# Two-layer hybrid decoder step: the head projections of latent attention in three rounded products

## The chip, the cores and the metric

The kernel runs on one core of a Trainium2 chip. The metric is the device time of one execution in microseconds (us), here the median of three runs. The engines are TensorE (PE in the rows; PEld is its weight load), VectorE (DVE), ScalarE (ACT), GpSimd (POOL) and SyncE (SP, in the rows SPq, which issues DMA transfers). SBUF is the on-chip memory with 128 partitions; PSUM holds the banks into which TensorE writes.

## The reference

Two decoder layers run over a prompt of 1040 tokens (16 meta tokens and 1024) and a sample group of 8 sequences with 4 tokens each, 1072 tokens in all. Layer 0 mixes tokens with latent attention, layer 1 with RWKV-7; each is followed by a dense squared-ReLU MLP. Only layer 0's attention matters here:

```
a    = rmsnorm(h) @ w_qkv_a              # 1024 -> 384 + 256 + 64
c_q  = rmsnorm(a[:, :384]); c_kv = rmsnorm(a[:, 384:640]); k_pe = rope(a[:, 640:])
q    = (c_q @ w_q_b)                     # 8 heads x (128 + 64)
w_kv_b: 256 -> 8 heads x (128 key columns + 128 value columns)
scores = q_nope . (c_kv @ w_uk) + rope(q_pe) . k_pe ; causal softmax ; weighted values ; @ w_o
```

All inputs and outputs are 32-bit floats. The outputs are the tokens of both groups, the new latents and rotary keys, and the RWKV states. The past latents of the sample group lie in pages that a page table names.

## The kernel before

**Data.** Tokens lie along the free axis: `hT` (128 x 8 x 1072) is the hidden state, `nT` its norm, `cq` (3 x 1072) and `ckv` (2 x 1072) the normed latents. The 1072 tokens are worked on in three `PIECES` of 384, 384 and 304 columns. A big scratch array `arena` holds everything else; names are places in it that are used again from stage to stage.

**Number formats.** A matmul on F32 operands is the exact one. A matmul on rounded operands (type fp32r) takes fewer bits. Where the kernel already uses *three rounded products* it writes x = x_hi + x_lo with x_hi the rounded value (made by ScalarE) and x_lo the rest (made by VectorE by subtraction) and adds x_hi w_hi, x_lo w_hi and x_hi w_lo in one bank. The scores and the MLPs do this already; the projections of the heads don't.

**Order of a stage.** Each engine has its own instruction stream. Two rings of four PSUM banks connect them: ring a (`BA`, drained by ScalarE) and ring v (`BV`, drained by VectorE). TensorE may fill a bank only when the one four fills earlier in that ring is drained. Between stages all engines wait for each other (`meet`).

**Latents.** TensorE projects `nT` (function `down`), sums squares, and turns the normed latents into rows (`ctok`), one bank for each of 11 tiles, which ScalarE copies out (L2283). VectorE norms `ckv` and then `cq` piece by piece (`norm_piece`, L3036 and L3039). SP loads the first pair's weights once `down` is finished (`load_pair(0)`).

**Heads.** The 8 heads go in 4 pairs; a loop does three pairs and the fourth stands behind it (`two_heads`). For each of the two heads of a pair, TensorE turns the key weights into `wukT`, then goes through ten query tiles of 104 rows in the order `Q_ORDER`: `scores(q)` into ring v; `value_rows` for n = 0, 2 and 3 into ring a; `sample_queries` at n = 3; `turn_probs(n - 2)`; `values` for two query tiles. VectorE takes the scores, adds the causal mask and finds the maxima (L3139 to L3149) and scales the probabilities by the inverse sum (L3156, L3159). ScalarE does the exponential (L2403) and copies banks of ring a. After the ten tiles there are three more steps n = 10, 11, 12 (the *tail*). In head 0's tail, `project(1, p)` computes query and key of head 1. In head 1's tail the *next* pair's work is done: `raw_queries` (the rotary part of both heads' queries), `rotated` (the matmul with `rot`), `project(0, p)`. ScalarE rounds these banks (L2364), VectorE makes the rests (L3123), and `split_rotated` (L3126) splits the rotated half.

**Weights of a pair.** `load_pair(i)` (L1733) issues four loads on SP: the query weights `wq`, twice the 64 rotary columns `wqp`, and the key/value weights `wkv`. SP also copies the cache pages that the page table names into `past_scratch`: `gather(first, n)` is a loop of n turns with two DMAs each (L1753). The order in SP's stream is:

```
for i in range(1, H // 2):
    gather((i - 1) * 32, 32)
    sp.wait_ge(wkv_used, i)
    load_pair(i)
gather(96, 32)
```

`wkv_used` is raised by TensorE after `sample_queries` of head 1. TensorE waits for the four loads (`wq_s`) at the head of `raw_queries`.

**Behind the heads.** The sample group attends to its past pages (loaded by SP, `load_seq`), then `added(0, ...)` multiplies with the output weights in four `QUARTERS` of the tokens and VectorE adds into `hT` (`adds`, L3051).

Of the kernel before, what the change touches and what calls it, by code (L numbers as in the profile page):

```python
# [14 lines left out]
ALU = mybir.AluOpType  # L15
# [83 lines left out]

HEADS_AT = {"q_hi": 31328, "q_lo": 31328 + T, "k_hi": 31328 + 2 * T, "k_lo": 31328 + 3 * T, "k2_hi": 37696, "k2_lo": 37696 + T}  # L100
# [116 lines left out]
def program(nc, A, O):  # L217
    ctx = ExitStack()
    with ctx:
# [52 lines left out]
        q2 = [exact(f"q2_{hh}", hh * T, T) for hh in range(2)]  # L272
        with ExitStack() as place:
# [42 lines left out]
        oT = m(KT, T)  # L316
        cq = m(3, T)
        ckv = m(2, T)
        kraw = m(T)
        kfull = m(T)  # L320
        qlat = m(3, DB, H * DS)
        wqp = m(512)[:, 0:384].rearrange("p (k n) -> p k n", k=3)
# [6 lines left out]
        n2(NQ, KVL + ROPE)  # L329
# [9 lines left out]
        wq = m2(3, 384)  # L339
        wkv = m2(2, 512)  # L340
# [157 lines left out]

        def mixtab(rows, at, n):
# [56 lines left out]
        wq_s, wq_used, wkv_used = sem("w_q_loaded"), sem("w_q_used"), sem("w_kv_used")  # L556
# [85 lines left out]
        def _(pe):  # L642
# [4 lines left out]
            wq_t, wkv_t, prob_t = Tally(wq_s), Tally(wkv_used), Tally(prob_s)  # L647
# [149 lines left out]
            def project(hh, p, when):  # L797
                at, w = PIECES[p]
                product(rv, lambda j: wq[:, j, hh * 192:hh * 192 + NOPE], lambda j: cq[:, j, at:at + w], 3, w=w)
                product(rv, lambda j: wkv[:, j, hh * 256:hh * 256 + NOPE], lambda j: ckv[:, j, at:at + w], 2, w=w)  # L800
                mark["projected"][when, hh, p] = rv.filled.n

            def two_heads(last):
                when = "last" if last else "loop"
                for hh in range(2):
# [3 lines left out]
                    ra.done(ins)  # L809

                    def value_rows(t0, n):
                        b = ra.bank()
                        for t in range(n):
                            for k in range(2):
                                ins = mm(b[0:QT, t * VH:(t + 1) * VH], ckv[:, k, (t0 + t) * QT:(t0 + t + 1) * QT],
                                         wkv[:, k, hh * 256 + NOPE:(hh + 1) * 256], k == 0, k == 1)
                        ra.done(ins)

                    def sample_queries():
# [7 lines left out]
                        if hh == 1:  # L827
# [39 lines left out]
                    for n in range(NQ + 3):  # L867
# [23 lines left out]
            raw_queries()  # L891
            rotated(0)
            for p in range(3):
                project(0, p, "first")
            split_t = [Tally(turned_s), Tally(second_s)]
            with pe.Fori(0, H // 2 - 1) as i:
# [5 lines left out]
                wq_t.enter(i, 64)  # L902
# [7 lines left out]
                wq_t.leave(H // 2 - 1)  # L910
# [778 lines left out]
        def _(sp):  # L1689
# [36 lines left out]

            lat_p = O["lat_p"][0, 0].rearrange("(t p) n -> p t n", p=QT)
# [2314 lines left out]
```

## Time and profile before

| | us |
|---|---|
| median of 3 runs (3303.43 to 3308.81) | 3307.88 |
| the profiled execution | 3305.95 |
| its span, first to last instruction | 3304.1 |
| TensorE busy / VectorE / ScalarE / GpSimd | 3176.3 / 1840.6 / 1333.0 / 1204.4 |
| stage of the heads, roughly | 142 to 541 |
| mean granted clock of TensorE | 0.991 |

"Busy" counts the time in which an engine executes; for TensorE this isn't the time at its peak. In the rows, `[1.50 <-X]` behind an instruction is the idle time of its engine just before it and what ended that time. The granted clock is given as a share of full speed.

### The profile page before, as it was taken

How to read it: one execution, taken by the hardware profiler on the slowest of the kernel's cores; microseconds unless marked ns; L12 is line 12 of the kernel's file. 1: busy time of each engine (PE TensorE's matmuls, PEld its weight loads, DVE VectorE, ACT ScalarE, POOL GpSimd, SP SyncE). 2: the span in 40 equal slices, each digit the busy share in tenths (PEclk: the TensorE clock that was granted, in tenths of full speed). 3: DMA queues.
4: the chain of work that ended last, by engine and by line, in shares of the span. 5: the costliest groups of instructions: out<-in, count | busy, mean ns of one | idle time of the engine just before them, and what ended most of it. 6: DMA issues, size and time to landing. Idle time of an engine off the chain costs nothing.

```text
span 3304.1 us, 69890 instructions
## 1 busy us (share of the span) xinstructions
PE 3176.3 (96%) x25744; PEld 2883.2 (87%) x25744; DVE 1840.6 (56%) x3139; ACT 1333.0 (40%) x2785; POOL 1204.4 (36%) x841
## 2 busy tenths in 40 slices
PE   8999999999999999999999999999999999999998
PEld 6688887687999999997999887877788899999998
DVE  3466663216544478757303377777734644457885
ACT  2244445512444533322213365566521354443332
POOL 0000000010766777731222222223213276677771
PEclk9999999999999999999999999999989999999999
DMA  3122224500444544432213201110152155454442
GB/s 112 43 79 66 69 74 147 179 13 20 151 157 157 184 133 142 133 109 69 90 53 114 99 14 34 33 40 27 31 170 51 46 164 157 157 184 141 140 141 77
DMA packets 306260, 330.39 MB, mean 100 GB/s; under 512 B 54350, under 2 KB 287745, under 8 KB 305954
## 3 DMA queue, kind: packets, MB, share of 16 engines
q1 hardware_dynamic: 300178, 308.64, 29.4%
q0 software_dynamic: 5904, 19.21, 1.8%
q8 instruction: 132, 2.16, 0.3%
q14 instruction: 46, 0.38, 0.0%
HBM read 232.05 MB, written 116.16 MB: 105 GB/s over the span
## 4 chain that ended last, share of the span: by engine, by line
PE 71%; DVE 8%; issue 6%; POOL 5%; PEld 3%; ACT 3%; SPq 2%; DMA 1%; DVEq 0%; POOLq 0%; PEldq 0%; ACTq 0%
PE bank L650 67%; PE bank L658 4%; PEld bank L650 3%; POOL wloA L2066 2%; POOL arena L2066 2%; DVE arena L3579 1%; SPq L1753 1%; DVE hT L3650 1%; POOL wloS L2066 1%; POOL table L2066 1%; SPq L1694 0%; SPq L1748 0%; DVE arena L3039 0%; DVE fb L3284 0%; DVE arena L3596 0%
## 5 line engine op out<-in xcount | busy, mean ns | idle before, releaser
L650 PE MATMUL bank<-arena 128*32 128x128 f32 (+18 forms) x7390 | 949.5, 317 | 37.5 <-DVE hT L3650 12.9
L650 PEld LDWEIGHTS bank<-arena 128*128 128x128 f32 (+9 forms) x7390 | 737.1, 166 | 223.0 <-issue 37.5
L2283 ACT COPY arena<-bank 128x512 f32<-128x512 f32 (+14 forms) x527 | 235.0, 484 | 627.8 <-PE bank L650 427.9
L2066 POOL TENSOR_TENSOR arena<-arena 128x512 f32<-128x512 f32 x120 | 164.9, 1374 | 605.0 <-PE bank L650 376.6
L2506 ACT ACTIVATE whiS<-arena 128x512 fp32r<-128x512 f32 x180 | 112.9, 627 | 406.8 <-POOL arena L2066 391.1
L2066 POOL TENSOR_TENSOR wloA<-arena,whiA 128x512 fp32r<-128x512 f32 x180 | 261.6, 1469 | 13.2 <-ACT whiA L2503 13.2
L2066 POOL TENSOR_TENSOR wloS<-arena,whiS 128x512 fp32r<-128x512 f32 x180 | 239.6, 1345 | 49.1 <-ACT whiS L2506 49.1
L3445 DVE TENSOR_TENSOR hT<-hT,bank 128x536 f32<-128x536 f32 x280 | 197.4, 706 | 80.6 <-PE bank L650 80.1
L658 PE MATMUL bank<-table,arena 128*128 128x128 f32 (+5 forms) x1422 | 181.4, 269 | 29.6 <-DVE arena L3159 13.1
L650 PE MATMUL bank<-hiT,whiS 128*128 128x268 f32 x768 | 199.2, 288 | 6.5 <-DVE loT L3284 3.7
L3289 DVE TENSOR_TENSOR arena<-std,bank 128x268 f32<-128x268 f32 x192 | 80.3, 431 | 219.2 <-PE bank L650 207.6
L658 PEld LDWEIGHTS bank<-table,arena 128*128 128x128 f32 (+5 forms) x1422 | 146.5, 135 | 55.4 <-issue 40.7
L3051 DVE TENSOR_TENSOR hT<-hT,bank 128x268 f32<-128x268 f32 (+2 forms) x112 | 52.2, 472 | 221.6 <-PE bank L650 221.1
L2059 POOL TENSOR_TENSOR q<-arena,q 64x1072 fp32r<-64x1072 f32 x4 | 9.8, 2461 | 440.8 <-ACT q L2371 440.8
L3386 DVE TENSOR_TENSOR arena<-arena 128x268 f32<-128x268 f32 x224 | 139.4, 662 | 41.4 <-ACT arena L2544 39.5
L650 PEld LDWEIGHTS bank<-hiT,whiS 128*128 128x128 f32 x768 | 145.7, 190 | 7.6 <-DVE loT L3284 4.4
L3530 DVE SCALAR_TENSOR_TENSOR x_mix<-arena,prm 128x384 f32<-128x384 f32 (+1 forms) x72 | 45.5, 704 | 169.3 <-PEq L1148 169.0
L2136 POOL TENSOR_TENSOR w_lo<-arena,w_hi 128x2048 fp32r<-128x2048 f32 x12 | 56.8, 4736 | 215.7 <-ACT w_hi L2681 215.7
L650 PE MATMUL bank<-hi,whiA 128*128 128x268 f32 x512 | 132.2, 287 | 3.3 <-DVE fb L3284 3.3
L650 PE MATMUL bank<-loT,whiS 128*128 128x268 f32 x512 | 132.2, 287 | 0.0
L650 PE MATMUL bank<-fb,whiS 128*128 128x268 f32 x512 | 131.8, 287 | 0.0
L650 PE MATMUL bank<-fb,whiA 128*128 128x268 f32 x512 | 131.6, 286 | 0.0
(320 smaller groups left out, 8533.1 us busy)
## 6 DMA issues: line engine op xcount, KB each, us to landing
u_scratch<-arena SPq DMA_DIRECT2D x480, 134.0 KB, 1.9
arena<-in_ffn_w_up SPq DMA_DIRECT2D x64, 512.0 KB, 4.1
arena<-u_scratch SPq DMA_DIRECT2D x56, 536.0 KB, 5.1
arena<-in_ffn_w_down SPq DMA_DIRECT2D x112, 256.0 KB, 4.2
arena<-u_scratch SPq DMA_DIRECT2D x56, 402.0 KB, 5.8
arena<-past_scratch SPq DMA_DIRECT2D x32, 640.0 KB, 7.0
past_scratch<-in_cache_kv_latent SPq DMA_DIRECT2D x128, 128.0 KB, 2.4
past_scratch<-in_cache_k_rope SPq DMA_DIRECT2D x128, 32.0 KB, 2.2
```

The costliest lines, as they stand in the source:

```text
L650: return pe.matmul(out, lhsT, rhs, start=first, stop=last, skip_group_check=group)
L658: return pe.transpose(out, src, ident[0:rows, 0:rows])
L1753: sp.dma_start(dst, src).then_inc(gather_s, 16)
L2066: return pool.tensor_tensor(out, a, b, op)
L2136: pool.tensor_tensor(w_lo[par][:, :, :], w_raw[par][:, :, :], w_hi[par][:, :, :].bitcast(F32), ALU.subtract).then_inc(wlo_s, 1)
L2283: lane.do(act.copy(dst, b if view is None else view(b)), ring.drained)
L2506: ins = act.activation(hi[name][:, :, :], s2t if name == "S2" else lo32[name], ACT.Copy)
L3051: lane.do(dve.tensor_tensor(hT[:, k, at:at + w], hT[:, k, at:at + w], b[:, 0:w], ALU.add), ring.drained)
L3289: dve.tensor_tensor(out, to, (BV, BA)[s][CHAIN[i]][:, 0:TS], ALU.add).then_inc(to_dve_b[layer].sem, 1)
L3386: dve.tensor_tensor(f.us[q, s], f.us[a, s], f.us[b, s], op).then_inc(diff_b[layer].sem, 1)
L3445: ins = dve.tensor_tensor(to[i], to[i], made, ALU.add)
L3530: ins = dve.scalar_tensor_tensor(out=x_mix[:, k, at:at + w], in0=DX[:, k, at:at + w], scalar=prm[:, k, R_MU + row:R_MU + row + 1], in1=nT[ ...
```

## The change

The projections of the heads (raw rotary queries, query and key of each head) are computed as three rounded products. For that:

- `cq`, `ckv` and the weights `wq`, `wqp` and the key half of `wkv` get a rounded and a rest tile. The rounded ones of `cq`, `ckv`, the key weights and a third of `wq` lie in the place of `hT`. So `hT` is written to DRAM after the tokens are in (`early_put`) and read back in four quarters behind the pages of the sample stage.
- ScalarE rounds and VectorE makes the rests of the latents piece by piece in the latent stage, where the pieces are ready. Those of the first pair's weights are made around the meeting of the engines; those of the next pair's in head 1, ScalarE at n = 1 and VectorE at n = 3.
- The value columns of `wkv` are copied (`w_value`) and the value rows use the copy, in F32 as before.
- The raw weights of the pairs 1 to 3 get places of their own. TensorE raises `wkv_used` already after head 1's turn of the key weights in the loop.
- TensorE waits for the rests (`lo_s`) instead of the loads; ScalarE waits for the loads (`wq_s`).

The diff, cut to its core (lines are indented less than in the file; tile places, loop bookkeeping and the imports of names are left out):

```diff
...
+    cq_lo, wqp_hi, wq_lo = [exact(name, LATENTS_AT[at], 3, n) for name, at, n in (("cq_lo", "cq", T), ("wqp_hi", "wqp", P), ("wq_lo", "wq", 384))]
...
-    wq_s, wq_used, wkv_used = sem("w_q_loaded"), sem("w_q_used"), sem("w_kv_used")
+    wq_s, lo_s, wkv_used = sem("w_q_loaded"), sem("latents_and_weights_split"), sem("w_kv_used")
+    early_put, hidden_back = sem("normed_hidden_stored"), [(tile_s[0], 32), (tile_s[1], 16), (tile_s[2], 16), (tile_s[3], 48)]
...
-        def raw_queries():
-            wq_t.expect(64)
-            pe.wait_ge(wq_s, wq_t.value())
-            for at, w in PIECES:
-                product(rv, lambda j: wqp[:, j, :], lambda j: cq[:, j, at:at + w], 3, w=w)
+        def projection(w_hi, w_lo, x_hi, x_lo, n, w):
+            b = rv.bank()
+            for k in range(n):
+                mm(b[:, 0:w], w_hi(k), x_hi(k), k == 0, False)
+                mm(b[:, 0:w], w_hi(k), x_lo(k), False, False)
+            for k in range(n):
+                ins = mm(b[:, 0:w], w_lo(k), x_hi(k), False, k == n - 1)
+            rv.done(ins)
+        def raw_queries(*split):
+            for (at, w), n in zip(PIECES, split):
+                lo_t.expect(n)
+                pe.wait_ge(lo_s, lo_t.value())
+                projection(lambda j: wqp_hi[:, j, :], lambda j: wqp_lo[j],
+                           lambda j: cq_hi[:, j, at:at + w], lambda j: cq_lo[:, j, at:at + w], 3, w)
...
             at, w = PIECES[p]
-            product(rv, lambda j: wq[:, j, hh * 192:hh * 192 + NOPE], lambda j: cq[:, j, at:at + w], 3, w=w)
-            product(rv, lambda j: wkv[:, j, hh * 256:hh * 256 + NOPE], lambda j: ckv[:, j, at:at + w], 2, w=w)
+            projection(lambda j: wq_hi[j][:, hh * 192:hh * 192 + NOPE], lambda j: wq_lo[:, j, hh * 192:hh * 192 + NOPE],
+                       lambda j: cq_hi[:, j, at:at + w], lambda j: cq_lo[:, j, at:at + w], 3, w)
+            projection(lambda j: wkn_hi[:, 2 * j + hh, :], lambda j: wkn_lo[:, 2 * j + hh, :],
+                       lambda j: ckv_hi[:, j, at:at + w], lambda j: ckv_lo[:, j, at:at + w], 2, w)
...
                 ra.done(ins)
+                if hh == 1:
+                    wkv_t.add(pe.drain())
...
                             ins = mm(b[0:QT, t * VH:(t + 1) * VH], ckv[:, k, (t0 + t) * QT:(t0 + t + 1) * QT],
-                                     wkv[:, k, hh * 256 + NOPE:(hh + 1) * 256], k == 0, k == 1)
+                                     w_value[:, 2 * k + hh, :], k == 0, k == 1)
...
                     ra.done(ins)
-                    if hh == 1:
+                    if last and hh == 1:
...
                         if n == NQ:
-                            raw_queries()
+                            raw_queries(5, 0, 0)
...
-        raw_queries()
+        raw_queries(6, 1, 1)
         rotated(0)
+        lo_t.expect(3)
+        pe.wait_ge(lo_s, lo_t.value())
...
+        sp.wait_ge(a_drained, 10)
+        sp.wait_ge(v_drained, 10)
+        sp.dma_start(h_d[:, :], hx[:, :]).then_inc(early_put, 16)
...
         def load_pair(i):
-            load(wq, wqd[:, :, bass.ds(i * 384, 384)], wq_t)
+            place = min(i, 1)
+            load(raw_q[place], wqd[:, :, bass.ds(i * 384, 384)], wq_t)
             for hh in range(2):
-                load(wqp[:, :, hh * ROPE:(hh + 1) * ROPE], wqd[:, :, bass.ds(i * 384 + hh * 192 + NOPE, ROPE)], wq_t)
+                load(raw_qp[place][:, :, hh * ROPE:(hh + 1) * ROPE], wqd[:, :, bass.ds(i * 384 + hh * 192 + NOPE, ROPE)], wq_t)
...
             sp.wait_ge(wkv_used, i)
+            if i == 1:
+                sp.wait_ge(out_s, out_t.n)
...
+        def load_hidden(q):
+            s, l = QUARTERS[q]
+            at = l * TH + s * TS
+            sp.dma_start(hT[:, :, at:at + TS],
+                         h_d.rearrange("p (k t) -> p k t", k=KT)[:, :, at:at + TS]).then_inc(hidden_back[q][0], 16)
+        sp.wait_ge(early_put, 16)
+        load_hidden(0)
...
             load(wo[half], w[:, 3 * half:3 + 5 * half, :], wo_t)
+        for q in (1, 2, 3):
+            load_hidden(q)
...
         for pair in range(H // 2):
-            pool.wait_ge(round_s, 14 * pair + 2)
+            pool.wait_ge(round_s, 18 * pair + 12)
...
-        def take_queries(p):
+        def take_queries(p, behind_first=None):
...
                 take(cq[:, k, at:at + w], P, w)
+                if k == 0 and behind_first is not None:
+                    behind_first()
...
-        take_queries(2)
+        def rounded(dst, src):
+            act.activation(dst, src, ACT.Copy).then_inc(round_s, 1)
+        def round_wq(place):
+            rounded(wq_hi_01[:, :, :], raw_q[place][:, 0:2, :])
+            rounded(wq_hi_2, raw_q[place][:, 2, :])
+        def round_cq(p):
+            at, w = PIECES[p]
+            act.wait_ge(norm_s, 7 + p)
+            rounded(cq_hi[:, :, at:at + w], cq[:, :, at:at + w])
+        act.wait_ge(early_put, 16)
+        for at, w in PIECES:
+            rounded(ckv_hi[:, :, at:at + w], ckv[:, :, at:at + w])
+        take_queries(2, lambda: round_cq(0))
...
+        wq_t = Tally(wq_s)
+        wq_t.expect(64)
...
+            if t == 4:
+                act.wait_ge(wq_s, wq_t.value())
+                rounded(wqp_hi[:, :, :], raw_qp[0])
...
+        round_cq(1)
...
+        round_cq(2)
+        rounded(wkn_hi, kv_part(wkv, 0))
+        round_wq(0)
+        act.copy(w_value, kv_part(wkv, 1))
...
                         turn(n - 2)
+                    if hh == 1 and not last and n == 1:
+                        wq_t.expect(64)
+                        act.wait_ge(wq_s, wq_t.value())
+                        rounded(wqp_hi[:, :, :], raw_qp[1])
+                        round_wq(1)
+                        rounded(wkn_hi, kv_part(wkv, 0))
+                    if hh == 1 and not last and n == 4:
+                        act.copy(w_value, kv_part(wkv, 1))
...
+        round_t, lo_t = Tally(round_s), Tally(lo_s)
+        def rest(out, raw, hi):
+            return lane.do(dve.tensor_tensor(out, raw, hi.bitcast(F32), ALU.subtract), lo_t)
+        def rounded():
+            round_t.expect()
+            dve.wait_ge(round_s, round_t.value())
+        def split_wqp(place):
+            rounded()
+            rest(wqp_lo_01[:, :, :], raw_qp[place][:, 0:2, :], wqp_hi[:, 0:2, :])
+            rest(wqp_lo_2[:, :], raw_qp[place][:, 2, :], wqp_hi[:, 2, :])
+        def split_wq(place):
+            rounded()
+            rest(wq_lo[:, 0:2, :], raw_q[place][:, 0:2, :], wq_hi_01[:, :, :])
+            rounded()
+            rest(wq_lo[:, 2, :], raw_q[place][:, 2, :], wq_hi_2)
+        def split_cq(p):
+            at, w = PIECES[p]
+            rounded()
+            rest(cq_lo[:, :, at:at + w], cq[:, :, at:at + w], cq_hi[:, :, at:at + w])
...
+            if p == 0:
+                for at, w in PIECES:
+                    rounded()
+                    rest(ckv_lo[:, :, at:at + w], ckv[:, :, at:at + w], ckv_hi[:, :, at:at + w])
+                split_cq(0)
...
                         scaled(n - 1)
+                    if hh == 1 and not last and n == 3:
+                        split_wqp(1)
+                        split_wq(1)
+                        rounded()
+                        rest(wkn_lo[:, :, :], kv_part(wkv, 0), wkn_hi)
...
+        split_wqp(0)
+        split_cq(1)
+        split_cq(2)
         take_raw_queries()
+        rounded()
+        rest(wkn_lo[:, :, :], kv_part(wkv, 0), wkn_hi)
+        split_wq(0)
...
                 s, l = QUARTERS[q]
+                if layer == 0 and ks[0] == 0:
+                    dve.wait_ge(hidden_back[q][0], hidden_back[q][1] + 16)
...
```

## Rows read from the trace of the kernel before

**Rows 1.** The page, part 4: the chain that ended last, share of the span by engine.

```profile
PE 71%; DVE 8%; issue 6%; POOL 5%; PEld 3%; ACT 3%; SPq 2%; DMA 1%; DVEq 0%; POOLq 0%; PEldq 0%; ACTq 0%
```

**Rows 2.** Stretches (us, busy us by engine, clock, DMA share, GB/s): the heads.

```profile
250.00:300.00 50.00, 48.29 (x306) 41.43 (x305) 33.09 (x82) 24.53 (x57) 2.47 (x1) 1.00 0.20 57
```

**Rows 3.** Timeline of TensorE (start, us, instruction, count, idle): latents, F32.

```profile
101.91 15.64 PE L650 MATMUL bank<-arena 128*128 128x384 f32 x48
```

**Rows 4.** Timeline of TensorE: rounded products of the MLP, 128 weight columns.

```profile
902.96 0.65 PE L650 MATMUL bank<-hiT,wloS 128*128 128x268 f32 x4
903.45 0.29 PE L650 MATMUL bank<-hiT,whiS 128*128 128x268 f32 x1
```

**Rows 5.** Timeline of SP: first and last of 32 turns, second loop.

```profile
152.19 0.74 SPq L1753 DMA_DIRECT2D past_scratch<-in_cache_kv_latent  x1
...
233.37 1.49 SPq L1694 DMA_DIRECT2D arena<-in_mla_w_q_b  x3
...
236.47 0.56 SPq L1753 DMA_DIRECT2D past_scratch<-in_cache_kv_latent  x1
...
326.13 1.45 SPq L1694 DMA_DIRECT2D arena<-in_mla_w_q_b  x3
```

**Rows 6.** The chain in order of time, then timeline of TensorE: tail of pair 0.

```profile
234.90 5.10 DMA arena<-in_mla_w_kv_b
...
240.12 6.92 PE L650 MATMUL bank<-arena 128*128 128x384 f32 x26 [1.50 <-DMA arena<-in_mla_w_kv_b]
```

**Rows 7.** Timeline of ScalarE: head 1 of pair 0, up to the second exponential.

```profile
206.27 0.61 ACT L2283 COPY arena<-bank 128x208 f32 x2 [1.64 <-PE bank L650]
...
210.99 1.17 ACT L2403 ACTIVATE arena<-arena 104x1040 f32<-104x1040 f32 x1
...
214.55 1.08 ACT L2403 ACTIVATE arena<-arena 104x936 f32<-104x936 f32 x1 [2.31 <-DVE arena L3149]
...
215.62 1.67 ACT L2283 COPY arena<-bank 104x512 f32<-104x512 f32 x4
```

**Rows 8.** Timeline of ScalarE, then of VectorE: latents and start of the heads.

```profile
118.10 1.16 ACT L2308 ACTIVATE arena<-arena 128x1152 f32<-128x1152 f32 x1
...
135.69 5.83 ACT L2283 COPY arena<-bank 104x320 f32<-104x320 f32 x11
...
155.29 0.48 ACT L2364 ACTIVATE k_hi<-bank 128x384 fp32r<-128x384 f32 x1
...
140.62 1.43 DVE L3039 SCALAR_TENSOR_TENSOR arena<-arena,prm,std 128x304 f32<-128x304 f32 x3
...
148.49 1.27 DVE L3075 TENSOR_TENSOR arena<-arena 128x1072 f32<-128x1072 f32 x1
```

**Rows 9.** Timeline of TensorE, then of VectorE: head 1, n = 3.

```profile
216.96 1.03 PE L650 MATMUL bank<-arena 128*104 128x128 f32 x8
...
221.12 0.59 DVE L3144 COPY arena<-bank 104x416 f32<-104x416 f32 x1 [2.52 <-PE bank L650]
```

**Rows 10.** Timeline of TensorE: the tokens turned at the start.

```profile
15.16 5.38 PE L658 MATMUL bank<-table,arena 128*128 128x128 f32 x24 [2.62 <-DMA arena<-in_x_prompt]
...
25.96 2.54 PE L658 MATMUL bank<-table,arena 128*128 128x128 f32 x24
```

**Rows 11.** Timeline: first scores of pair 0, then last split and scores at pair 1.

```profile
160.86 0.43 PE L650 MATMUL bank<-k_hi,q_hi 128*104 128x416 f32 x1 [1.05 <-DVE k_lo L3123]
...
259.38 0.47 DVE L3123 TENSOR_TENSOR k_lo<-bank,k_hi 128x304 fp32r<-128x304 f32 x1 [0.55 <-ACT k_hi L2364]
...
260.82 0.43 PE L650 MATMUL bank<-k_hi,q_hi 128*104 128x416 f32 x1
```

**Rows 12.** Stretches: a low clock at the start.

```profile
18.00:20.00 2.00, 2.00 (x11) 2.00 (x11) 0.69 (x1) 0.86 (x2) 0.00 (x0) 0.50 1.02 348
```

**Rows 13.** Stretches: behind the input loads.

```profile
41.00:128.00 87.00, 87.00 (x289) 54.72 (x288) 32.35 (x42) 10.22 (x17) 0.00 (x0) 1.00 0.00 0
```

**Rows 14.** Timeline of TensorE: products with the output weights.

```profile
668.82 67.46 PE L650 MATMUL bank<-arena 128*128 128x268 f32 x288 [0.33 <-DVEq L630]
```

More of the change, by code:

```diff
@@ L97 @@
     at["dn_hi"] = [at["w"][2 * n] for n in (2, 3, 4, 5)]
+LATENTS_AT = {"cq": 17152, "kfull": 23584, "wqp": 25424, "wq": 28080, "wkv": 29232}
 HEADS_AT = {"q_hi": 31328, "q_lo": 31328 + T, "k_hi": 31328 + 2 * T, "k_lo": 31328 + 3 * T, "k2_hi": 37696, "k2_lo": 37696 + T}
@@ L272, in program @@
         q2 = [exact(f"q2_{hh}", hh * T, T) for hh in range(2)]
+        cq_lo, wqp_hi, wq_lo = [exact(name, LATENTS_AT[at], 3, n) for name, at, n in (("cq_lo", "cq", T), ("wqp_hi", "wqp", P), ("wq_lo", "wq", 384))]
+        wq_hi_01, wqp_lo_01 = exact("wq_hi_01", LATENTS_AT["kfull"], 2, 384), exact("wqp_lo_01", LATENTS_AT["kfull"] + 2 * 384, 2, P)
+        wqp_lo_2, wkn_lo = exact("wqp_lo_2", LATENTS_AT["wqp"] + 3 * P, P), exact("wkn_lo", LATENTS_AT["wkv"], 4, NOPE)
+        assert 2 * 384 + 2 * P <= NP
+        cq_hi, ckv_hi, ckv_lo = x_hi[:, 0:3, :], x_hi[:, 3:5, :], x_hi[:, 5:7, :]
+        wkn_hi = x_hi[:, 7, 0:4 * NOPE].rearrange("p (k n) -> p k n", k=4)
+        wq_hi_2 = x_hi[:, 7, 4 * NOPE:4 * NOPE + 384]
+        wq_hi, wqp_lo = [wq_hi_01[:, 0, :], wq_hi_01[:, 1, :], wq_hi_2], [wqp_lo_01[:, 0, :], wqp_lo_01[:, 1, :], wqp_lo_2[:, :]]
         with ExitStack() as place:
@@ L316, in program @@
         oT = m(KT, T)
+        assert m.at == LATENTS_AT["cq"]
         cq = m(3, T)
@@ L319, in program @@
         kraw = m(T)
+        assert m.at == LATENTS_AT["kfull"]
         kfull = m(T)
         qlat = m(3, DB, H * DS)
-        wqp = m(512)[:, 0:384].rearrange("p (k n) -> p k n", k=3)
+        assert m.at == LATENTS_AT["wqp"]
+        m(512)
         past_at = m.at
@@ L328, in program @@
         n2 = Carve()
-        n2(NQ, KVL + ROPE)
+        n2(2 * T)
+        wkv = n2(2, 512)
+        n2(NQ * (KVL + ROPE) - n2.at)
+        raw = [Carve(c.at + first * T) for first in (3, 6)]
+        raw_q, raw_qp = [t(3, 384) for t in raw], [t(3, P) for t in raw]
+        assert all(t.at <= c.at + first * T for t, first in zip(raw, (5, 8)))
         ctok_new = n2(KVL + ROPE)
@@ L338, in program @@
         m2 = Carve(m.at)
-        wq = m2(3, 384)
-        wkv = m2(2, 512)
+        assert m2.at == LATENTS_AT["wq"]
+        m2(3, 384)
+        assert m2.at == LATENTS_AT["wkv"]
+        m2(4, NOPE)
+        w_value = m2(4, VH)
         qpe = m2(T)
@@ L497, in heads, with kv_part @@
             return t.rearrange("p (h w) -> p h w", h=n, w=w)
+        def kv_part(t, part):
+            return t.rearrange("p k (h a n) -> p (k h) a n", h=2, a=2)[:, :, part, :]
         def mixtab(rows, at, n):
@@ L646, in _ @@
             sq_t, norm_t = Tally(sq_s), Tally(norm_s)
-            wq_t, wkv_t, prob_t = Tally(wq_s), Tally(wkv_used), Tally(prob_s)
+            lo_t, wkv_t, prob_t = Tally(lo_s), Tally(wkv_used), Tally(prob_s)
             def mm(out, lhsT, rhs, first, last, group=False):
@@ L901, in _ @@
                 prob_t.enter(i, 2 * NQ)
-                wq_t.enter(i, 64)
+                lo_t.enter(i, 5)
                 wkv_t.enter(i, 1)
@@ L909, in _ @@
                 prob_t.leave(H // 2 - 1)
-                wq_t.leave(H // 2 - 1)
+                lo_t.leave(H // 2 - 1)
                 wkv_t.leave(H // 2 - 1)
@@ L1773, in load_seq @@
                          past_d[n * NPG + 4 * piece:n * NPG + 4 * piece + 4].rearrange("n p f -> p n f"), page_t[n % 3][piece])
-            sp.wait_ge(wkv_used, H // 2)
+            sp.wait_ge(wkv_used, H // 2 + 1)
             load_seq(0, range(3))
@@ L2429, in _ @@
                 exp_t.enter(i, 2 * NQ)
+                wq_t.enter(i, 64)
                 two_heads(i, False)
+                wq_t.leave(H // 2 - 1)
                 ring.drained.leave(H // 2 - 1, "act heads")
@@ L3194, in _ @@
                 ring.drained.enter(i, HEADS_V)
-                round_t.enter(i, 14)
+                round_t.enter(i, 18)
+                lo_t.enter(i, 5)
                 lane.order.enter(i, DVE_HEADS)
@@ L3204, in _ @@
                 round_t.leave(H // 2 - 1)
+                lo_t.leave(H // 2 - 1)
             two_heads(H // 2 - 1, True)
```

1 line of the change is left out of this document (removed).

## The prediction

> **What bounds the kernel now.** I read the page first. Its chain of waits [rows 1] lies on TensorE for 71% of the span and on SP's queue for 2%, and this 2% is what decides here. Next the table by stretches: in the head stage TensorE is busy 48.29 of 50 us at a granted clock of 1.00, VectorE 33.09, ScalarE 24.53 [rows 2]. So the matmuls set the pace there, with little slack elsewhere. Then the timelines of TensorE, ScalarE and VectorE over one head pair, and last SP's own timeline and the chain in order of time. In that chain the stretch from 152 to 240 us isn't TensorE's: it runs along SP's loop that copies 32 cache pages, through the weight loads queued behind it, to TensorE, which waited 1.5 us for them at 240.12 [rows 5, 6]. The reader should see how close that was: SP gives the second pair's weights only at 233.37, when the loop is over, and they are whole at 240.
>
> **Gain on TensorE.** An F32 matmul stands in the trace as two records. 48 records of 384 columns take 15.64 us [rows 3], 0.326 us each, so one F32 product costs 0.652 us, 1.70 ns a column. A rounded product on 128x128 weights is one record: four of 268 columns start at 902.96 and the next one at 903.45 [rows 4], 0.49/(4 x 268) = 0.457 ns a column. Three of them cost 1.37. Over the 1072 tokens a weight block costs 1.82 us before and 1.47 after, 0.35 less. A head pair has 3 such blocks for the raw rotary queries and 2 x 5 for the two heads, 13, and there are 4 pairs: 52 x 0.35 = 18.2 us, if TensorE alone decided. The value rows stay in F32 with the same counts: nothing.
> A rule weighed here: the Trainium skill (FP8 and Floating Point Precision, TensorE Precision Notes) says that true FP32 makes four passes through the array. Three passes in place of four would leave a quarter of 1.82, 0.455 us a block and 23.7 us in all; the rows show the rounded products 10% dearer for each pass than that, and I go by the rows (by the page's rule, of what TensorE's own tails give, the sum below would be some 4 us lower).
>
> **Where that gain lands.** Head 0's tail (three pieces of the next head's projections, 5 blocks, 1.75 us) is TensorE bound, and VectorE's last split follows the projection with it: four times -1.75 = -7.0. Head 1's tail loses 2.8 of TensorE work (8 blocks), but VectorE's chain (raw queries, rotation, the long split of the rotated half, four splits) ends at 259.38 + 0.47 and the scores start at 260.82 [rows 11]: under 1 us of slack, and that chain gets only 1.05 from the raw queries and some 0.55 from a wait for ScalarE. I take -2.1, three times: -6.3. The last pair has no such tail.
>
> **The start of the heads.** All engines meet at about 142.1. VectorE ends its last norm then, ScalarE its 11 records of key rows at 141.5 [rows 8]; after the change it also waits, before row tile 4 (at 137.8), for the first pair's weights. These were issued as in the loop, the last about 1.5 us after the first, and landed about 5 us later: at 138.6, 0.8 us lost. It rounds 384 columns (0.48) and then cq's second piece (1152 columns, as the square of 1152 that took 1.16; both [rows 8], and sizes between them are on the line through the two). So the meeting is 0.8 + 0.5 + 1.2, less the 0.5 by which ScalarE was early: +1.95. Behind it the raw queries' products are shorter by 1.05 but wait for the splits of pieces 1 and 2: 0.2 better. Then VectorE, whose chain from the straight product (1.27 us for 1072 columns [rows 8]) to its last split decides the first scores at 160.86 [rows 11], does three more splits, of 512, 768 and 384 columns. 304 columns take 0.47 [rows 11] and 1072 take 1.27, so 1.04 ns for each column more: 0.69 + 0.95 + 0.55 = 2.2. TensorE's shorter projections (-1.75) are hidden under that chain. 1.95 - 0.2 + 2.2, and I take +3.8, between +1 (weights in time, splits interleaved) and +6.
> The splits of ckv and of cq's first piece fall into idle time of both engines before 134 us and cost nothing; if the cover were gone they would cost the 4 us of VectorE that they are.
>
> **The wait that is added.** In the first three pairs ScalarE now waits, in head 1 ahead of its second exponential, for the *next* pair's weights. Before, only TensorE waited for them, at the tail some 28 us later. The release is earlier (after head 1's turn of the key weights), but SP isn't waiting for a release: load_pair(1) stands behind 32 turns of the page loop, which run from 152.19 to 233.37, 2.53 us each [rows 5], limited by SP itself, since each turn issues two small copies. The diff leaves that order as it was. SP starts with the meeting, 1.95 later, so the weights are whole at 240.12 + 1.95 = 242.1. ScalarE then rounds 384, 768, 384 and 512 columns, 0.48 + 0.82 + 0.48 + 0.59 = 2.4, before the exponential: 244.5. Without the wait it would start at 214.55 [rows 7] + 3.8 - 1.75 = 216.6. That is 27.9 late. Queued behind it are the drain of the second group of value rows and of the turned probabilities; TensorE has four banks in that ring and stops before its third group of value rows, which ran at 216.96 [rows 9], while ScalarE's drain of the group before ended at about 216.2. With that 0.75 of slack TensorE loses 27.1. VectorE waits for the same exponential; nobody has work to put into the hole. What is given back is the 1.5 of [rows 6]: the weights are there at the tail.
> After such a hole TensorE starts slowly. Before, after two short waits for the first tokens, the same 24 transposes took 5.38 us from 15.16, with 0.50 granted from 18 to 20, and 2.54 us from 25.96 [rows 10, 12]: 2.8 dearer at the lower level (1.2 GHz against 2.4). I take +2.5, between 0 and 6.
>
> **Pairs 1 and 2.** Pair 1 begins 99.96 us after pair 0 [rows 11], so its head 1's turn was at 306.0; with +3.8 - 1.75 + 27.1 + 2.5 - 1.5 - 2.1 - 1.75 = +26.3 it comes at about 332. SP's second loop took 2.80 us a turn (236.47 to 326.13 [rows 5]); shifted by 1.95 it ends at 328, so the release decides. From the turn: drain and wake-up 0.4, four issues 1.5, landing 5.1, 7.0 us. ScalarE is at that point 6.2 us after the turn (206.0 to 212.2 [rows 7]), waits 0.8 to 1.3 and rounds for 2.4, against an idle time of 2.31: about 1 late, of which 0.75 is slack. I take +0.5 each, between 0 and 3: +1.0. VectorE's five splits there (2048 columns, 3.0 us) come before the copy at 221.12, ahead of which it idled 2.52 [rows 9]; the rest is off the chain. The later copy of the value weights falls into 4 us of idle ScalarE.
>
> **The hidden state.** hT's place is now used by the rounded latents, so 4.39 MB are written out and read back. From 41 to 128 us the DMA engines do nothing [rows 13]; at the 348 GB/s of 18 to 20 us [rows 12] that is 12.6 us there, done long before ScalarE asks at 120. Back: the first quarter is read with the last pages, the other three (3.3 MB, 9.5 us) behind the output weights. Each quarter takes TensorE 67.46/4 = 17 us of output products [rows 14], and only the first is wanted at once. Nothing; if it came late, at most the 9.5 us.
>
> **The sum** against the profiled execution (span 3304.1, its time 3305.95, 1.9 below the median of 3307.88): +3.8 - 7.0 - 6.3 - 1.5 + 27.1 + 2.5 + 1.0 = +19.6, so 3325.5. Everything after the heads is TensorE bound and moves as a block.
>
> **Rivals.**
> (a) The stall doesn't come: the weights are whole when ScalarE asks, in pair 0 as in the others. Price: the sum without 27.1 and 2.5, with +0.5: -9.5, 3296.5, faster. It decides if the load leaves SP before about 206 us. For it: the release comes earlier in the program; against it: SP's rows at 1 issue after another up to 233.
> (b) The page loop of the first pair runs at the second's 2.80 us a turn. Same code, another place in the program, and new instructions stand ahead of it: 32 x 0.27 = 8.6 more, 3334.
> (c) The three rounded products save what they say, but the start and the boundary of pairs cost more (the upper bounds: +2 and +5 there): 3332.
> (d) Part of the stall is absorbed: no clock is lost, the boundary of pairs gives its full 2.8, pairs 1 and 2 cost nothing: -2.5 - 2.1 - 1.0, 3320. That no gain at all comes from the rounding (rounded products as slow as F32 ones) is excluded by [rows 4].
>
> **Chances.** The stall with the loop at 2.53 us a turn: 0.78, own range 3318 to 3333, (c) and (d) inside or at its edges. (b) 0.10. (a) 0.06. A case between (a) and (d) that lands near no change, the stall cut to about 15 us by something I don't see: 0.06. A measurement of this kernel can tell about 0.2%, 6.6 us, from no change. So faster 0.06, same 0.06, slower 0.88. The range 3314 to 3337 leaves out (a), half of the middle case and the upper edge of (b).
>
> **What would show it.** In the trace after: one idle time of TensorE of some 27 us at about 219 to 246, ended by ScalarE, with ScalarE's ended by the DMA of the key/value weights; no DMA wait at 270; the low level after it; 13 blocks a pair at 1.47 us; first scores at 164.7; the last pair's scores free of waits. I am wrong if ScalarE's wait there is under 20 us, if load_pair(1) is issued before 230, or if the gap between the two kernels isn't already +19 to +20 where the sample stage begins.

## The result and the profile after

| | before | after |
|---|---|---|
| median | 3306.04 (5 runs, 3303.43 to 3308.81) | 3325.23 (5 runs, 3320.40 to 3330.47) |
| ratio | | 1.0057, 95% interval 1.0046 to 1.0068 |
| the profiled execution / its span | 3305.95 / 3304.1 | 3330.47 / 3328.7 |
| TensorE / VectorE / ScalarE busy | 3176.3 / 1840.6 / 1333.0 | 3172.6 / 1864.2 / 1346.1 |

The change makes the kernel 19.2 us slower; 19.6 had been forecast against the profiled execution. The profiled execution of after is the slowest of its five, 5 us above its median, so places are compared by times inside the trace and not by the whole spans. ScalarE's square of 1152 columns in the latents starts at 118.10 before [rows 8] and at 118.46 after, so 0.4 of every gap below is there already.

TensorE is busy 4 us less and the span is 25 us longer. Page of after, part 4, the chain that ended last by engine:

```profile
PE 53%; DVE 7%; POOL 7%; PEld 6%; issue 6%; ACT 3%; DMA 1%; DVEq 0%; POOLq 0%; PEldq 0%; ACTq 0%; SPq 0%
```

These shares must not be set beside those of [rows 1]: they add up to 83%, because the chain of after is followed back only to a load of cached pages at 560.12 us, and nothing of the heads is in it. In the kernels below with a shorter page loop it reaches the start of the kernel: with 22 turns PE has 73% and SPq 0%, with 27 turns PE 71% and SPq 2%. So the rows of the first pair have to be read themselves. SP of after, timeline: the last turns of the first page loop, then the second pair's weights (it answers [rows 5]):

```profile
234.27 0.54 SPq L1798 DMA_DIRECT2D past_scratch<-in_cache_kv_latent  x1
235.07 0.52 SPq L1798 DMA_DIRECT2D past_scratch<-in_cache_k_rope  x1
235.86 1.48 SPq L1735 DMA_DIRECT2D arena<-in_mla_w_q_b  x3
237.38 0.49 SPq L1735 DMA_DIRECT2D arena<-in_mla_w_kv_b  x1
```

ScalarE of after, timeline, and TensorE behind it (the number in brackets is the idle time before the instruction, and what ended it; before, the exponential started at 214.55 [rows 7] and the third group of value rows at 216.96 [rows 9]):

```profile
242.80 0.52 ACT L2412 ACTIVATE wqp_hi<-arena 128x384 fp32r<-128x384 f32 x1 [23.40 <-DMA arena<-in_mla_w_kv_b]
243.23 0.83 ACT L2412 ACTIVATE wq_hi<-arena 128x768 fp32r<-128x768 f32 x1
243.96 1.02 ACT L2412 ACTIVATE x_hi<-arena 128x384 fp32r<-128x384 f32 x2
244.89 1.06 ACT L2497 ACTIVATE arena<-arena 104x936 f32<-104x936 f32 x1
...
246.56 1.82 PE L675 MATMUL bank<-arena 128*104 128x128 f32 x7 [22.29 <-ACT arena L2341]
```

Read it from SP to TensorE. The loads leave SP at 235.86 because the loop is over then; they are whole at 242.8; ScalarE, which wants them only to round weights that the next tail needs, has stood for 23.4 us with the second exponential of this head queued behind; TensorE finds no free bank and stands for 22.3. The view of waits of ScalarE from 140 us on (line, releaser: us in total, times, longest) says that this is all of it. The other three waits share 2.8 us: 1.80 at the start of the heads, 0.64 and 0.38 in pairs 1 and 2.

```profile
ACT wqp_hi L2412 <- DMA arena<-in_mla_w_kv_b: 26.2, 4, 23.4
```

After it TensorE starts at the lower level, 0.50, or 1.2 GHz. Stretches of after (us; busy us of PE, PEld, DVE, ACT, POOL; granted clock, DMA share, GB/s):

```profile
246.00:252.00 6.00, 5.44 (x27) 5.38 (x28) 4.66 (x13) 3.49 (x12) 0.00 (x0) 0.50 0.22 59
252.00:254.00 2.00, 2.00 (x8) 1.70 (x7) 0.49 (x1) 0.71 (x4) 0.00 (x0) 0.56 0.29 82
254.00:256.00 2.00, 2.00 (x13) 1.96 (x12) 1.43 (x4) 0.00 (x0) 0.00 (x0) 1.00 0.21 66
```

The gap between the two kernels, read at the first product of the scores of each head ([rows 11] has the first two of before) and where a stage begins:

| | before | after | gap | step | forecast |
|---|---|---|---|---|---|
| pair 0, head 0 | 160.86 | 167.44 | +6.6 | +6.6 | +3.8 |
| pair 0, head 1 | 206.11 | 213.27 | +7.2 | +0.6 | -1.75 |
| pair 1, head 0 | 260.82 | 289.21 | +28.4 | +21.2 | +26.0 |
| pair 2, head 0 | 359.09 | 383.42 | +24.3 | -4.1 | -3.35 |
| pair 3, head 0 | 457.36 | 477.57 | +20.2 | -4.1 | -3.35 |
| sample stage | 541.14 | 560.14 | +19.0 | -1.2 | -1.75 |
| output products | 668.82 | 690.10 | +21.3 | +2.3 | 0 |

### The profile page after: what moved, and what is told of

It reads as the page before. It is cut to its first block, busy times and chain, and to the rows that moved or that the text cites. A ratio compares the mean times of both kernels' runs of the same rounds, so it can differ in the third digit from the quotient of the medians.

```text
span 3328.7 us, 70283 instructions
## 1 busy us (share of the span) xinstructions
PE 3172.6 (95%) x25900; PEld 2910.0 (87%) x25900; DVE 1864.2 (56%) x3165; ACT 1346.1 (40%) x2811; POOL 1203.4 (36%) x841
## 4 chain that ended last, share of the span: by engine, by line
PE 53%; DVE 7%; POOL 7%; PEld 6%; issue 6%; ACT 3%; DMA 1%; DVEq 0%; POOLq 0%; PEldq 0%; ACTq 0%; SPq 0%
PE bank L675 51%; PEld bank L675 6%; POOL wloA L2124 3%; PE bank L683 2%; POOL arena L2124 2%; DVE arena L3718 1%; POOL wloS L2124 1%; DVE hT L3789 1%; POOL table L2124 1%; ACT whiS L2602 0%; DVE arena L3735 0%; DVE arena L3135 0%; DVE fb L3423 0%; ACT arena L2876 0%; DVEq L3923 0%
## 5 line engine op out<-in xcount | busy, mean ns | idle before, releaser
L675 PE MATMUL bank<-arena 128*128 128x268 f32 (+19 forms) x7078 | 854.0, 310 | 56.3 <-ACT arena L2341 26.9
L675 PEld LDWEIGHTS bank<-arena 128*128 128x128 f32 (+10 forms) x7078 | 679.0, 165 | 208.2 <-issue 36.2
L675 PEld LDWEIGHTS bank<-arena,hT 64*64 64x64 f32 (+1 forms) x1920 | 113.3, 151 | 21.2 <-issue 21.2
```

The lines of the kernel that those rows point to most:

```text
L675: return pe.matmul(out, lhsT, rhs, start=first, stop=last, skip_group_check=group)
```

## The experiments

Every kernel below starts from the changed one. They ran in two groups, each beside its own runs of the kernel before: first the kernels with 22 and 27 turns, with F32 products and with the changed start, then that last one again and the two with filler products. Across groups the ratios to the kernel before are compared.

**Is it the place of the load in SP's stream?** The first of SP's four loops made shorter; the turns taken away are made up in the last loop, so all 128 pages are still copied (run e1_loop_22).

```
+            turns = (0, 22, 54, 86)
             for i in range(1, H // 2):
-                gather((i - 1) * 32, 32)
+                gather(turns[i - 1], turns[i] - turns[i - 1])
...
-            gather(96, 32)
+            gather(turns[3], 128 - turns[3])
```

> The changed kernel, only SP's page loop cut elsewhere: 22 turns ahead of the second pair's weights instead of 32, then 32, 32 and 42. Theory (the stall is SP's order: the weights stand behind the page loop): the 23 us wait of ScalarE in pair 0 falls to the 0.5 to 1 us that pairs 1 and 2 show, the low clock behind it goes too, pair 0 becomes as long as pair 1 (94.2 us instead of 121.8), so 3325.2 - 27.6 = 3297.6 us, faster than the kernel before by some 8. Rival (ScalarE's roundings and VectorE's splits in head 1 are too long for the place, the weights only the last of several waits): most of the stall stays, 3320 or more. Rival (the page copies are the real bound, and a later end of the loop meets the sample stage): the gain comes in pair 0 and is lost before the sample stage, 3310 or more.

Measured: 3297.23 (9 runs, 3291.74 to 3302.19) beside 3305.61 for the kernel before (29 runs), ratio 0.9972 (0.9961 to 0.9983). The second kernel cuts the first loop to 27 turns, `turns = (0, 27, 59, 91)` (run e2_loop_27):

> As the run with 22 turns, but 27 turns ahead of the second pair's weights (then 32, 32, 37). Theory: each turn delays the release by 2.54 us, one for one. Five turns more than 22 are 12.7 us, of which the wait already on the edge takes none: a TensorE idle time of some 10 to 11 us in pair 0 instead of 22.3, the low clock after it still there (some 2 us), so about 12 to 13 us above the run with 22 turns, 3310. Rival (only the whole loop matters, for instance by a shared queue): no middle value, either 3298 or 3325.

Measured: 3311.96 (10 runs, 3306.75 to 3317.95), ratio 1.0015 (1.0005 to 1.0025). Timelines with 22 turns: the load on SP, then ScalarE's first rounding:

```profile
208.86 0.52 SPq L1798 DMA_DIRECT2D past_scratch<-in_cache_k_rope  x1
211.68 1.48 SPq L1735 DMA_DIRECT2D arena<-in_mla_w_q_b  x3
...
218.50 0.53 ACT L2413 ACTIVATE wqp_hi<-arena 128x384 fp32r<-128x384 f32 x1 [0.35 <-DMA arena<-in_mla_w_kv_b]
```

And with 27 turns, with TensorE's row:

```profile
219.26 0.52 SPq L1798 DMA_DIRECT2D past_scratch<-in_cache_k_rope  x1
220.06 1.48 SPq L1735 DMA_DIRECT2D arena<-in_mla_w_q_b  x3
...
226.94 0.52 ACT L2413 ACTIVATE wqp_hi<-arena 128x384 fp32r<-128x384 f32 x1 [13.42 <-DMA arena<-in_mla_w_kv_b]
...
230.70 2.03 PE L675 MATMUL bank<-arena 128*104 128x128 f32 x8 [12.30 <-ACT arena L2342]
```

With 32, 27 and 22 turns ScalarE waits 23.40, 13.42 and 0.35 us, and the time is 3325, 3312 and 3297. At 32 and 27 the load follows the last copy within 0.8 us, so the loop decides; at 22 SP waits some 2 us, from 209.4 to 211.68, for TensorE's release, and the release decides. The part of head 1 in pair 0 (its first scores to those of pair 1) takes 75.94, 65.87 and 49.95 us, and 49.95 is also what it takes in pair 1 of the changed kernel (333.47 to 383.42). So the hole costs 75.94 - 49.95 = 26.0 us, of which 22.3 is TensorE's idle time and 3.7 the slow start behind it; at 27 turns 15.9, 12.3 and 3.6. The stall and its cause are shown: an edit that touches nothing but SP's order takes away 28 us of median, and what is left of the change is a gain of 8.4. The middle value with 27 turns excludes that only the whole loop matters.

**What do the rounded products give by themselves?** The kernel with 22 turns, with one F32 product in place of the three, on the same rounded halves. All roundings and splits are kept; the two products with a low part are left out (run e6_f32_products).

```
-                    mm(b[:, 0:w], w_hi(k), x_hi(k), k == 0, False)
-                    mm(b[:, 0:w], w_hi(k), x_lo(k), False, False)
-                for k in range(n):
-                    ins = mm(b[:, 0:w], w_lo(k), x_hi(k), False, k == n - 1)
+                    ins = mm(b[:, 0:w], w_hi(k).bitcast(F32), x_hi(k).bitcast(F32), k == 0, k == n - 1)
```

> As the run with 22 turns, with all roundings, splits and waits, but TensorE does one F32 product on the rounded tiles in place of the three rounded products (the rests take no part in the result). It prices the rounding alone. Prediction's terms: four head-0 tails at 1.75 and three head-1 tails at 2.1 are 13.3, and the start 1 or less: 13 to 15 us above the run with 22 turns, 3311 to 3313. If TensorE alone decided everywhere: 18.2. Rival (VectorE and ScalarE decide the tails): 8 or less.

Measured: 3312.32 (10 runs, 3307.22 to 3314.18), ratio 1.0015 (1.0004 to 1.0025), 15.1 above the kernel with 22 turns. Of the 18.2 us of TensorE work 15.1 arrive in the time. First scores of pair 1, head 0 and head 1, TensorE of this kernel and then of the one with 22 turns:

```profile
266.13 0.43 PE L675 MATMUL bank<-k_hi,q_hi 128*104 128x416 f32 x1
...
312.06 0.43 PE L675 MATMUL bank<-k_hi,q_hi 128*104 128x416 f32 x1 [0.42 <-issue]
```

```profile
261.98 0.43 PE L675 MATMUL bank<-k_hi,q_hi 128*104 128x416 f32 x1
...
306.26 0.43 PE L675 MATMUL bank<-k_hi,q_hi 128*104 128x416 f32 x1 [0.43 <-issue]
```

Head 0's part of pair 1 takes 45.93 against 44.28, head 1's (312.06 to 364.54, and 306.26 to 356.26) 52.48 against 50.00: the rounding gives 1.65 of the 1.75 in one tail and 2.5 of the 2.8 in the other.

**Why did the heads start 2.8 us later than forecast?** In after, TensorE's timeline shows two short idle times around the meeting and, behind them, products of 384 columns 0.32 us apart instead of 0.175 (the first two, one of the last slow ones, and one of the quick ones behind them, of 304 columns):

```profile
140.82 2.34 PE L683 MATMUL bank<-table,arena 128*104 128x128 f32 x9 [0.96 <-ACT arena L2341]
145.47 0.66 PE L675 MATMUL bank<-x_hi,wqp_hi 128*128 128x384 f32 x1 [2.31 <-DVE wqp_lo L3196]
145.93 0.52 PE L675 MATMUL bank<-cq_lo,wqp_hi 128*128 128x384 f32 x1
...
150.09 0.52 PE L675 MATMUL bank<-cq_lo,wqp_hi 128*128 128x384 f32 x1
...
151.51 0.30 PE L675 MATMUL bank<-cq_lo,wqp_hi 128*128 128x304 f32 x1
```

The level fell at about 141 us, behind the idle time of 0.96, and was low already when the 2.31 us came. The granted clock there, stretches of after and then of before:

```profile
141.00:142.00 1.00, 1.00 (x5) 0.41 (x3) 1.00 (x3) 1.00 (x4) 0.00 (x0) 0.55 0.00 0
142.00:150.00 8.00, 5.69 (x19) 4.95 (x19) 3.88 (x6) 5.11 (x9) 0.00 (x0) 0.50 0.29 71
150.00:152.00 2.00, 2.00 (x10) 2.00 (x10) 0.44 (x1) 0.00 (x0) 0.00 (x0) 0.66 0.78 209
```

```profile
142.00:150.00 8.00, 7.13 (x23) 4.30 (x24) 3.11 (x6) 0.00 (x0) 0.00 (x0) 1.00 0.52 132
```

The kernel with 27 turns has the same instructions as after up to here, and shows how much of the miss belongs to one execution. The square of 1152 columns, ScalarE's wait for the first pair's weights and the first scores, in after and then with 27 turns:

```profile
118.46 1.16 ACT L2366 ACTIVATE arena<-arena 128x1152 f32<-128x1152 f32 x1
139.93 0.52 ACT L2412 ACTIVATE wqp_hi<-arena 128x384 fp32r<-128x384 f32 x1 [1.80 <-DMA arena<-in_mla_w_kv_b]
```

```profile
116.85 1.16 ACT L2367 ACTIVATE arena<-arena 128x1152 f32<-128x1152 f32 x1
137.49 0.52 ACT L2413 ACTIVATE wqp_hi<-arena 128x384 fp32r<-128x384 f32 x1 [0.99 <-DMA arena<-in_mla_w_kv_b]
...
142.35 0.66 PE L675 MATMUL bank<-x_hi,wqp_hi 128*128 128x384 f32 x1 [2.31 <-DVE wqp_lo L3197]
...
163.12 0.43 PE L675 MATMUL bank<-k_hi,q_hi 128*104 128x416 f32 x1 [2.02 <-DVE k_lo L3248]
```

With 27 turns the weights came 0.8 us sooner, TensorE didn't stand at the row tiles, and the level was low only from 142.2 to 145.6. From the square to the first scores it takes 42.76 us before, 48.97 in after and 46.27 with 27 turns: the same start costs 6.2 us in one execution and 3.5 in the other, against 3.8 forecast. The kernels with 22 turns (wait 1.69, low from 139.5 to 149.7) and with F32 products are like after.

Three kernels test the start. The first (run e3_loop_22_start) is the one with 22 turns, with ScalarE's rounding of `wqp` (and its wait for the weights) behind the last row tile, and the rounding of cq's second piece behind the meeting:

```
-                if t == 4:
-                    act.wait_ge(wq_s, wq_t.value())
-                    rounded(wqp_hi[:, :, :], raw_qp[0])
...
-            round_cq(1)
+            act.wait_ge(wq_s, wq_t.value())
+            rounded(wqp_hi[:, :, :], raw_qp[0])
             meet(act, here)
...
+            round_cq(1)
             round_cq(2)
```

> As the run with 22 turns, and the start changed: ScalarE waits for the first pair's weights and rounds the rotary columns behind its last row tile instead of ahead of tile 4, and rounds cq's second piece behind the meeting of the engines instead of ahead of it. Theory (the start is late by ScalarE's work ahead of the meeting and by TensorE's low clock that the idle times there bring): the meeting comes 2.5 to 3 us earlier, the clock stays at 1.00 in the raw queries (which took 7.3 us at the low level and would take 4.4), first scores 3 to 5 us earlier, so 3 to 5 us below the run with 22 turns. Rival (VectorE's chain of splits and rotation alone sets the first scores): 2 us or less.

Measured: 3294.10 (8 runs, 3289.90 to 3300.33), ratio 0.9966 (0.9954 to 0.9979); first scores at 162.72 instead of 166.23, though the clock still fell, from 142.2 to 145.6. The difference of 3.1 is of the size expected, but the intervals overlap, so it is not shown; counted from the square, the first scores come 3.0 us earlier than with 22 turns and only 0.5 earlier than in the execution with 27. Once more beside the next two kernels (run e3b_again):

> The kernel of e3_loop_22_start once more, as the base of the two kernels beside it. Expected: 3294 us, first scores at about 163 (162.7 then), the first ten or so of the raw queries' 384-column products at 0.32 us each and the others at 0.175.

Measured: 3292.18 (6 runs, 3289.79 to 3294.51) beside 3304.42 for the kernel before (13 runs), ratio 0.9963 (0.9951 to 0.9975). Both measurements say that this kernel is some 12 us faster than the kernel before, and so some 30 faster than the changed one. How much of the 12 the changed start gives beyond the 8.4 of 22 turns stays open within the intervals.

The other two (runs e4_filler and e5_start_filler) are meant to keep TensorE at work in the two idle times, with products that nobody reads:

```
+            def keep_busy(n):
+                rv.wait_drained()
+                for j in range(n):
+                    mm(BV[rv.filled.n % 4][:, 0:384], ident, kraw[:, 0:384], True, True)
...
+                if t == 8:
+                    keep_busy(1)
...
             meet(pe, here)
+            keep_busy(3)
```

> The kernel of e1_loop_22 with four F32 products of 384 columns that nobody reads, on TensorE, into a free bank: one ahead of row tile 8, where TensorE idled 0.85 us, and three behind the meeting, where it idled 2.31 us before the raw queries. Nothing else changes. Theory (the start of the heads came out 2.8 us later than forecast because the granted clock fell in these idle times, so that some 20 of the raw queries' products cost 0.32 us instead of 0.175): the clock stays at 1.00 from 134 us on, the raw queries take some 4.5 us from their first product instead of 7.3, first scores at 163.3 or so instead of 166.2, whole time 3294.5, 2 to 3 below e1_loop_22. Rival 1 (the low level doesn't matter, as the raw queries lie beside VectorE's splits, which take as long as they took): first scores within 0.7 us of 166.2, time 3297. Rival 2 (the level falls for another reason than idle TensorE): the clock still falls at about 141 to 142 and the fillers push the raw queries back: 3298.

> The kernel of e3_loop_22_start with the same four products on TensorE, one ahead of row tile 8 and three behind the meeting. There the low level covered only the first ten of the raw queries' products, 10 x 0.145 = 1.45 us. Theory: clock at 1.00 throughout, first scores 0.7 to 1.5 us earlier than the kernel beside it (162.7 then), time 3292.5 to 3293.5. Rival 1 (VectorE's splits set the first scores there): no difference, 3294. Rival 2 (the fillers delay the first product): 0.3 to 1 later.

Measured: 3294.14 (7 runs, 3290.05 to 3298.87), ratio 0.9969 (0.9958 to 0.9980), for the first, against 0.9972 without the products; 3293.52 (6 runs, 3291.52 to 3295.79), ratio 0.9968 (0.9956 to 0.9980), for the second, against 0.9963. No gain in either: as a remedy they fail. The first missed its expectation in the trace too: first scores at 166.97, where 163.3 was expected. As a test of the level the second one serves. TensorE of it, and its clock:

```profile
142.07 2.20 PE L675 MATMUL bank<-arena,table 128*128 128x384 f32 x6 [0.96 <-ACTq L655]
143.81 0.63 PE L675 MATMUL bank<-x_hi,wqp_hi 128*128 128x384 f32 x1
144.28 0.34 PE L675 MATMUL bank<-cq_lo,wqp_hi 128*128 128x384 f32 x1
```

```profile
142.00:150.00 8.00, 7.36 (x35) 6.09 (x36) 5.24 (x8) 4.20 (x6) 0.00 (x0) 1.00 0.53 134
```

From the first raw product to VectorE's straight product behind the last one it takes 5.45 us there, at 1.00 throughout; 6.74 in its base (0.58 from 142 to 146, 0.99 after that); and 7.87 in after. So the lower level costs 1.3 in the base and 2.4 in after, with the same products; with 27 turns the same way takes 6.67, so 1.2. But the six records of filler hold the first raw product back by 1.4 us (143.81 against 142.42), and the first scores stand at 163.36 against 163.26. In the first filler kernel the clock fell from 144 to 148 in spite of them, and most of the filler itself ran at the lower level. So the price of the level is shown; what makes it fall is not: an idle time of 0.96 us ahead of 142.07 was followed by 1.00 here, and one of 0.96 in after by 0.50.

The low level isn't bound to one place, either. In after it comes again behind 2.02 us of idle TensorE at the first scores, and head 0's part takes 45.83 us:

```profile
167.44 0.43 PE L675 MATMUL bank<-k_hi,q_hi 128*104 128x416 f32 x1 [2.02 <-DVE k_lo L3247]
```

```profile
166.00:172.00 6.00, 4.56 (x21) 4.14 (x22) 3.02 (x8) 1.34 (x2) 0.00 (x0) 0.72 0.28 73
```

With 27 turns the same idle time (2.0 us before 163.12) is followed by 1.00, and the part takes 44.26. Over the seven profiles with rounded products (the changed kernel and six made from it), this part takes 44.3 in three (27 turns, the repeated base, the first filler kernel) and 45.8 in four; in the kernel with F32 products it is as long as in pair 1, 45.9, so there was no low stretch; its idle time there was 1.18. The Trainium skill (TensorE: Matmul & The Clock Gate, Part 1) says of the start of a kernel that one and the same kernel differs from run to run in how many of its matmuls fall into the slow level. The seven profiles show the like in the middle of one, with a difference of 1.5 us in one place.

## Why the prediction was right, and which steps missed

The mechanism, its place and its sign were right, and several terms of the sum were mis-sized. By the prediction's own steps:

- **The wait.** Forecast: weights whole at 242.1, exponential at 244.5, TensorE from 219 to 246. Measured 242.8, 244.89, and TensorE starts again at 246.56. The idle time is 22.3 and not 27.1, because TensorE reached it 5 us later than forecast: the end of the hole hangs on SP's loop and doesn't move when TensorE comes later. This is why the start's miss doesn't appear in the total.
- **The start, mis-sized: +6.6 instead of +3.8.** Four terms. Meeting: SP's first issue behind it went from 142.13 to 144.73, +2.6 (1.95 forecast; ScalarE waited 1.80 for the weights, and 0.8 had been taken). Raw queries: VectorE's straight product went from 148.49 [rows 8] to 153.34, that is +2.25 beyond the meeting, where -0.2 stood; 2.4 of it is the low level, and without it the term would be -0.15. VectorE's three splits: +1.94 (2.2). The rest: -0.2. The steps that missed are that ScalarE's wait for the weights was taken as 0.8, and that no cost of the clock was put at the start. The forecast did use the level, but only behind the long hole; it didn't ask what the later weights and the wait for VectorE's first split do to a TensorE that had stood for 1.24 us there before and stands for 0.96 and 2.31 now. With 27 turns, where the wait was 0.99 and the low stretch shorter, the same start costs 3.5, so part of this miss is the one execution's.
- **Head 0's tail in pair 0, mis-sized: +0.6 instead of -1.75.** 1.5 of it is the second low stretch. In pair 1 the part went from 45.29 to 44.26, -1.0. The rounding gives its 1.65 there (the kernel with F32 products), so 0.6 of cost remains in this part that I can't name.
- **Pair 0, head 1: +21.2 instead of +26.0.** The hole 22.3 (27.1), the slow start 3.7 (2.5, between 0 and 6), and the rest of the part -4.7, from 54.71 to 49.95 (-1.5 and -2.1 forecast).
- **The boundaries of pairs, mis-sized: -4.1 a pair instead of -3.35.** Head 1's part fell by 3.0 in pair 1 (52.98 to 49.95). The rounding gives 2.5 of the 2.8 (2.1 forecast), and the 0.5 that was put down for late weights isn't there: ScalarE waits 0.64 and 0.38 us for them, and its idle time took that. That VectorE's chain held back less than the 1 us of slack in [rows 11] suggested because it begins earlier as well is my reading, and no run tests it.
- **The size of the gain.** 18.2 us by the rate of [rows 4]; 15.1 arrived. Rounded products of 384 columns follow each other at 0.175 us, 0.457 ns a column. The rule of the Trainium skill that was weighed (FP8 and Floating Point Precision, TensorE Precision Notes: four passes for true FP32) would have made 23.7 of it; the row's rate decided, and it held. By that rate a rounded product is 8% dearer than a quarter of an F32 product (0.457 against 1.70/4 ns a column), not 10% as the forecast has it; the sum doesn't use this figure.
- **The hidden state: nothing, as forecast,** as far as the trace shows: no wait of any engine in after is ended by its return. That the sample stage takes 2.3 us longer in the profiled execution was not forecast. It isn't the hidden state, which the kernel with 22 turns reads back too: there the stage takes 127.70 us, and 127.68 before. What differs is the length of the low level at the end of the stage: 12.6 us or so in both, but 16.7 in the repeat of the changed start, where the stage takes 129.28, and 19.4 with 27 turns (129.47). In after it is 16.5; the 1.6 us of the repeat and one DMA wait of 0.67 us for cached pages at 566.98 make up the 2.3. Why the level lasts longer stays open. Behind this stage the profiled execution of after loses another 3.3 us (2638.6 against 2635.3); with 22 turns that part takes 2635.2, so the rounding doesn't cause it.
- **The rivals.** (a), no stall, 3296.5, was not what happened, but it is the price of the repaired kernel: 3297.23 with 22 turns. (b), the loop at 2.80 us a turn, is excluded by SP's rows: 154.75 to 235.86 is 81.1 us for 32 turns, 2.53 each. (c) was half right: the start is dearer and the boundaries are cheaper. (d) is right about the boundaries and pairs 1 and 2, and wrong about the clock.

So +19.0 where the sample stage begins, against +19.6 forecast, is a sum of misses that offset each other: 2.8 + 2.4 at the start and in head 0, -4.8 in pair 0's head 1, -1.5 in pairs 1 and 2, +0.5 at the end. The first two and the third are one thing seen twice, the fixed end of the hole. The offset isn't luck there, but the forecast hadn't stated it. That the medians, 19.2 apart, come within 0.4 us of the forecast is partly luck: the five runs of after lie 10 us apart, and the profiled one ends 24.6 us behind that of before.

## What to carry to other kernels

When an engine is made to wait for a load earlier than before, look at the instruction that stands ahead of that load in the issuing engine's stream, not at the semaphore that releases the buffer: here the release came some 23 us before the issue (head 1's scores start at 213.27, the load leaves at 235.86), and ten turns of a copy loop moved to a later place were worth 28 us. The Trainium skill's rule (DMA: Bandwidth & Descriptors, Rules for kernel authors) to issue a DMA early and wait for it late names both halves; the change moved the wait forward and left the issue, and the traces agree with 23.4 us of ScalarE's time at 32 turns against 0.35 at 22. And a stall whose end is fixed by another engine swallows every cost and every gain ahead of it, so count those again for the kernel in which the stall is repaired: there the start moved first scores by 3 us in the trace, and the medians by 3.1, within their noise.

## What the hardware showed that was not expected

TensorE's granted clock fell to 0.50 at about 141 us in after, behind an idle time of 0.96 us and ahead of one of 2.31, and stayed there to 151, which cost 2.4 us; before had stood for 1.24 us in the same place at 1.00 throughout, and with 27 turns, where only the idle time of 2.31 was there, the level was low for 3.4 us and cost 1.2. The same 2.0 us of idle time at the first scores was followed by a low stretch in four profiles of seven. Such an idle time is worth its own length or some 1.2 to 2.4 us more, and one profile doesn't tell which.
